# Up projection: the four weight sums of each tile on VectorE instead of GpSimd

**Trace summary.** The page is one execution under the profiler, slowest core; times in us unless marked ns, Lnnn a source line. Parts: engine busy times, 40 slices in busy tenths (PEclk is TensorE's granted clock), DMA queues, the critical chain, the costliest instruction groups (busy, mean ns, idle before and its releaser), DMA issues.

```text
span 1407.4 us, 22364 instructions
## 1 busy us (share of the span) xinstructions
PE 1308.3 (93%) x7871; PEld 1205.1 (86%) x7871; DVE 962.5 (68%) x1478; ACT 589.1 (42%) x1021; POOL 571.0 (41%) x432
## 2 busy tenths in 40 slices
PE   5899899889998799997899999999999999999995
PEld 3689899789988677897899999999999888788784
DVE  7565659673467688879877768677755655855846
ACT  5442124334345624454344444444434444343440
POOL 1002999333333121339566675766656610000000
PEclk9899999989999899999999999999999999999998
DMA  9432231463335432201231322223121496394771
GB/s 341 133 91 83 65 89 45 144 193 82 91 98 182 153 118 103 75 31 54 70 107 57 108 78 85 93 69 108 62 86 48 136 318 196 125 306 134 231 241 48
DMA packets 150412, 171.65 MB, mean 122 GB/s; under 512 B 9832, under 2 KB 109508, under 8 KB 150084
## 3 DMA queue, kind: packets, MB, share of 16 engines
q1 hardware_dynamic: 149854, 165.93, 37.2%
q0 software_dynamic: 288, 4.72, 0.8%
q10 hardware_dynamic: 197, 0.06, 0.0%
HBM read 142.88 MB, written 27.80 MB: 121 GB/s over the span
## 4 chain that ended last, share of the span: by engine, by line
PE 73%; DVE 13%; issue 4%; DMA 3%; ACT 3%; POOL 3%; SPq 0%; POOLq 0%; DVEq 0%; ACTq 0%
PE ps L1315 10%; PE ps L1313 10%; PE ps L1314 10%; PE ps L969 10%; PE ps L1349 6%; PE ps L1351 6%; PE ps L1350 6%; DVE qk L2346 2%; DVE aacc L2364 2%; PE ps L921 2%; DMA adaw<-in_w_ada 2%; PE ps L880 1%; PE ps L1189 1%; PE ps L1191 1%; PE ps L1190 1%
## 5 line engine op out<-in xcount | busy, mean ns | idle before, releaser
L2658 DVE SCALAR_TENSOR_TENSOR ps<-gs,taps,ps 128x945 f32<-128x945 f32 (+2 forms) x176 | 215.8, 1226 | 37.9 <-ACT ps L1736 32.4
L2036 POOL TENSOR_TENSOR rstd<-mv,neghalf 128x1 f32<-128x1 f32 x27 | 25.1, 931 | 340.1 <-DVE mv L2545 332.1
L969 PE MATMUL ps<-h1hi,whi 128*128 128x384 f32 x432 | 155.4, 360 | 0.0
L969 PE MATMUL ps<-h1lo,whi 128*128 128x384 f32 x432 | 147.9, 342 | 0.0
L969 PE MATMUL ps<-h1hi,wlo 128*128 128x384 f32 x432 | 147.8, 342 | 0.0
L1888 POOL TENSOR_TENSOR wlo<-raw,whi 128x512 fp32r<-128x512 f32 x50 | 74.3, 1488 | 76.3 <-ACT whi L1431 29.2
L1313 PE MATMUL ps<-thi,xhi 128*128 128x288 f32 x320 | 95.6, 299 | 4.3 <-issue 4.3
L1313 PE MATMUL ps<-thi,whi 128*128 128x288 f32 x320 | 94.2, 294 | 2.3 <-POOL wlo L1888 2.3
L1315 PE MATMUL ps<-thi,xlo 128*128 128x288 f32 x320 | 95.5, 298 | 0.0
L1314 PE MATMUL ps<-tlo,xhi 128*128 128x288 f32 x320 | 95.3, 298 | 0.0
L1315 PE MATMUL ps<-thi,wlo 128*128 128x288 f32 x320 | 94.4, 295 | 0.0
(11 more groups left out here) (404 smaller groups left out, 4022.1 us busy)
## 6 DMA issues: line engine op xcount, KB each, us to landing
raw<-in_w_down SPq DMA_DIRECT2D x132, 256.0 KB, 3.3
raw<-in_w_up SPq DMA_DIRECT2D x78, 256.0 KB, 3.3
u_rows<-ub SPq DMA_DIRECT2D x22, 576.0 KB, 2.9
ur<-u_rows SPq DMA_DIRECT2D x66, 192.0 KB, 3.5
adaw<-in_w_ada SPq DMA_DIRECT2D x24, 512.0 KB, 4.0
raw<-in_w_in SPq DMA_DIRECT2D x40, 256.0 KB, 4.2
adaw<-in_w_ada SPq DMA_DIRECT2D x8, 1024.0 KB, 10.9
Dm<-scan_rows SPq DMA_DIRECT2D x18, 256.0 KB, 4.6
```

The costliest lines, as they stand in the source:

```text
L969: last = mm(ps[:, bank, 0:GN], a[:, n % 2, k * P:(k + 1) * P], b[:, kk, grp(g)], start=(kk == 0 and a is whi and b is h1hi), stop=(kk == K ...
L2658: step(stt(a3[:, ro, co], g3[:, ri, ci], taps[:, tap:tap + 1], a3[:, ro, co], ALU.mult, ALU.add), 2 + m)
```

**Old kernel.**

| | before |
|---|---|
| time, median of 3 runs | 1409.03 us (1407.51 to 1412.31) |
| the profiled execution: time / span | 1409.17 us / 1407.4 us |
| mean granted TensorE clock | 0.968 |
| TensorE busy | 1308.3 us (93%) |
| VectorE busy | 962.5 us (68%) |
| ScalarE busy | 589.1 us (42%) |
| GpSimd busy | 571.0 us (41%) |
| chain that ended last | PE 73%, DVE 13%, issue 4%, DMA 3%, ACT 3%, POOL 3% |

**Task.**

```python
def conv_ffn(h, rows, cols, w_up, w_dw, b_dw, w_down):     # h: 1024 latent + 128 context tokens, 1024 wide
    up = h @ w_up                                            # w_up: 1024 x 5632
    a, g = jnp.split(up, 2, axis=-1)
    g4 = g.reshape(B, rows, cols, D_FF)
    g4 = lax.conv_general_dilated(g4, w_dw..., (1, 1), 'SAME', feature_group_count=D_FF)   # 3x3 depthwise
    g = g4.reshape(B, L, D_FF) + b_dw
    return (jax.nn.gelu(g) * a) @ w_down
```

**Modification.** GpSimd's function `s_sum` moves to VectorE with its waits. VectorE calls it twice behind a convolution and twice behind `u_make`, for the next tile; ahead of the loop three sums stand before the first convolution and one behind it. GpSimd keeps the low parts. The loads get two waits that the order of GpSimd's program gave before.

```diff
@@ SyncE, up_loads
-                for q in (2, 0):
-                    load_block(q, col, raw[:, q, :])
+                load_block(2, col, raw[:, 2, :])
+                sp.wait_ge(wlo_pool, s_lo(b, jj, 0))
+                load_block(0, col, raw[:, 0, :])
                 load_block(3, col, raw[:, 3, :] if jj % 2 else raw3b[:, :])
@@ SyncE, first loads of the down projection
+            sp.wait_ge(*lo_ready(U_DOWN - N_PROD))
             for q in (0, 2):
@@ GpSimd
-            def s_sum(b, jj, q):
...
             def ahead(b, jj):
                 for n in range(4):
-                    s_sum(b, jj, n)
                     s_low(b, jj, n)
@@ VectorE
+            def s_sum(b, jj, q):
+                def landed(slot):
+                    dve.wait_ge(raw_in[slot], 16 * N_BODY * b + 16 * (U_S // RAWN + jj + 1))
+                def formed(n):
+                    dve.wait_ge(wsum_ready, 4 * N_BODY * b + (V_0 + 4 * jj + n))
+                def raw_lo_done(n):
+                    dve.wait_ge(wlo_pool, s_lo(b, jj, n) - N_PROD)
+                a22 = raw3b[:, :] if jj % 2 else raw[:, 3, :]
+                if q == 0:
+                    landed(2)
+                    landed(3)
+                    raw_lo_done(1)
+                    args = (raw[:, 2, :], a22, ALU.add)
+                elif q == 1:
+                    landed(0)
+                    raw_lo_done(2)
+                    formed(1)
+                    args = (wsum[:, 0, :], raw[:, 0, :], ALU.subtract)
+                elif q == 2:
+                    raw_lo_done(4)
+                    args = (raw[:, 0, :], raw[:, 2, :], ALU.subtract)
+                else:
+                    landed(1)
+                    raw_lo_done(5)
+                    formed(2)
+                    args = (raw[:, 1, :], wsum[:, 1, :], ALU.subtract)
+                tt(wsum[:, q, :], *args).then_inc(wsum_ready, 1)
+            def next_sum(b, jj, q):
+                if jj < N_BODY - 1:
+                    s_sum(b, jj + 1, q)
+                else:
+                    s_sum(b + 1, 0, q)
-            def seven(b, jj, blk=None):
+            def seven(b, jj, blk=None, more=True):
                 conv(j + (N_PLAIN + jj - 1), 1 - par)
                 if blk is not None:
                     ada3(b, jj, blk)
+                if more:
+                    next_sum(b, jj, 0)
+                    next_sum(b, jj, 1)
                 dve.wait_ge(pe_unit, s_unit(b, jj, 4) + 1)
...
                 u_make(j + (N_PLAIN + jj - 1), 1 - par, 8 * j + (UO_0 + 16 * ((N_PLAIN + jj - 1) // 2)))
                 load_taps(i)
+                if more:
+                    next_sum(b, jj, 2)
+                    next_sum(b, jj, 3)
                 dve.wait_ge(pe_unit, s_unit(b, jj, 5) + 1)
...
             t_sum(0)
             t_sum(1)
             t_sum(3)
+            for q in range(3):
+                s_sum(0, 0, q)
             conv(0, 0)
+            s_sum(0, 0, 3)
             t_sum(2)
             u_make(0, 0, None)
...
             for jj in range(N_BODY):
-                seven(BODIES - 1, jj)
+                seven(BODIES - 1, jj, None, jj < N_BODY - 1)
```

**Outcome.** The edit cost 0.77% of the run time.

| | before | after |
|---|---|---|
| time, median (lowest to highest) | 1408.27 us (1405.0 to 1413.54), 6 runs | 1418.71 us (1416.96 to 1420.04), 6 runs |
| ratio after / before | | 1.0077, 95% interval 1.0054 to 1.0099 |
| profiled execution, span | 1407.4 us | 1417.4 us |
| mean granted TensorE clock | 0.968 | 0.964 |

What follows compares the result with a forecast made beforehand. TensorE bounds the steady part, VectorE the stage's start. Wait of 7 to 8 us, sums of 1.8 and 1.8 us, about 11 us, less 1 to 2 us of collisions: 1409 + 10.5 = 1419.5 us, range 1413 to 1426 us.

Steps and rivals of the forecast that it cites:

- That the tiles behind the first take the sums for nothing: Steady up projection: four sums cost VectorE 2.4 us per tile and fit in its 4.2 us of idle time.
- That GpSimd's relief buys nothing in these tiles: Steady up projection: less work on POOL (GpSimd) gains nothing, since TensorE never waits for it.
- The wait of 7 to 8 us for the load: Start of the stage, ahead of the first convolution: VectorE stands 7 to 8 us until slot 3's block lands.
- The three sums at 1.8 us: Ahead of the first convolution: three sums take VectorE 1.8 us, more where they collide with POOL's low part.
- The fourth sum and the two ahead of `val` at 1.8 us: Start of the stage: the fourth sum and the two next ones ahead of val add 1.8 us on VectorE.
- 1 to 2 us given back by fewer collisions: Start of the stage: POOL, with fewer operations, should give back 1 to 2 us of collisions with VectorE.
- Nothing behind takes up the delay: Behind the start of the stage: TensorE is full to the end, so the whole delay stays, 10.5 us.
- The way to a faster kernel: Start of the stage: collisions vanish, slot lands early, the 4.27 us wait shrinks; 1404 us; chance of faster 0.06.
- The way to a slower one: Every tile: sums collide with POOL and make VectorE the limit, near 1430 us; no chance of its own given.

**Why the prediction was right, and which of its terms was mis-sized.**

**The main cause.** The change puts three sums of the first seven-product tile ahead of VectorE's first convolution in this stage, and they need a weight block that lands 7 us after VectorE gets there. Behind that wait VectorE works without a gap up to the `val` addition of that tile, in which it adds two products, and TensorE's product 6, the last of the tile's seven, waits for that addition. From VectorE's first token sum (a sum of blocks of the tokens, 2304 wide) to the start of product 6, called the path here, it took 82.24 us instead of 70.46 us, 11.8 us more. TensorE is full for the rest of the up projection and never makes it up. The same sums put behind the convolution left the kernel at 1408.97 us, ratio 1.0017 to the kernel before with an interval that holds 1. With only the first tile's four sums on VectorE the ratio was 1.0071, with only the other tiles' 1.000. The wait alone, put into the kernel before, lengthened the path by 6.71 us; three additions alone, without a wait, by 2.17 us (their timed ratio, 1.0046, says more than that, and why stays open).

**That the tiles behind the first take the sums for nothing** held. TensorE ran 606 matmuls in 80 us before and after, a tile is 22.26 us in both, and VectorE's idle time ahead of `val` went from some 3.2 us in a steady tile to some 1.7 us. A sum was costed at 0.6 us and takes 0.68 us. The margin is thinner than these numbers say: with only the first tile's sums given back to GpSimd, one or two sums in each tile met a low part of GpSimd and took some 1.7 us, VectorE had no idle time ahead of `val`, and some 1.0 us was left before TensorE would have waited.

**That GpSimd's relief buys nothing in these tiles** held: 104 us less work there, with no wait of TensorE for it to shorten.

**The wait of 7 to 8 us for the load** held: 6.96 us of idle time in the profile, 7.05 us on the path. VectorE was ready 1.25 us later than in the trace before, and so was the load, since the whole stage began later.

**The three sums at 1.8 us** was the term mis-sized: they held VectorE for 5.18 us. The prediction had allowed "more where they collide" but put no number on it. The first one ran beside a 2304-wide low part of GpSimd (the subtraction that leaves what an operand's rounded high part lacks) and took 2.74 us. It ended at 648.65 us, 0.55 us after that low part (642.93 + 5.17 = 648.10), as if it had waited for its end and then run. The third, beside a 512-wide low part, took 1.78 us and ended 0.55 us after that one (651.17 and 650.62 us). The Trainium skill says in "SBUF — State Buffer", section "SBUF: two separate sides", that the port pair which VectorE and GpSimd share is an exclusive lock, held for the whole instruction, where VectorE reads two SBUF operands and GpSimd reads SBUF too. The trace agrees in both directions: 2.74 us instead of 0.69 us for the sum, and 3.59 us instead of 1.29 us for a GpSimd low part beside VectorE's token sums.

**The fourth sum and the two ahead of `val` at 1.8 us** held: 0.60 and 1.33 us.

**1 to 2 us given back by fewer collisions** held, and was a little low: 2.22 us, above all the two low parts of the token sums on VectorE, 7.20 us before and 5.01 us after.

**Nothing behind takes up the delay** held in the tiles behind, 22.26 us each as before, but not to the last microsecond: the path is 11.78 us longer, and the profiled spans differ by 10.0 us only. The stage began 1.25 us later in the trace after, which adds to the 11.78 us, and 3.0 us came back behind product 6 (724.3 us to the end before, 721.3 us after). Some 1.7 us of these are one tile that took 27.33 us before and 25.67 us after, as the granted clock fell in it before and not after (below); the other 1.3 us aren't assigned.

**The sum.** 1419.5 us was predicted and 1418.71 us measured, and that closeness is luck in part. The prediction's terms add up to 8.6 to 10.6 us, and it took 10.5 us, near their upper end. Against that stood 3.4 us too little for the three sums and nothing for the 3.0 us that came back behind product 6, and these two nearly cancelled. The way to a faster kernel that the prediction named (no collisions, the load landing early, the wait of product 6 shrinking, 1404 us) didn't come: the load landed no earlier in the stage, and product 6 waited 4.43 us instead of 4.27 us. The way to a slower one (VectorE as the limit in every tile, near 1430 us) didn't come either, with some 1.7 us of idle time left in a steady tile.

**What to carry to other kernels.**

Work moved to an engine with idle time is free only where that time lies; ask at each place whether the engine's next instruction is on somebody's path, and above all in the first pass, where there is no loop behind to hide a wait. An engine takes its instructions in order: here the convolution, which needed no load, stood behind sums that waited 6.96 us for one. Put such an instruction behind the work that is ready; that reordering alone gave back 10.3 us of the 11.8 us on the path. Cost a short two-operand VectorE instruction by what GpSimd runs at that moment, not by its own time.

**What the runs showed of the hardware that was not expected.**

The same 512-wide addition of VectorE took from 0.68 to 2.74 us, by what GpSimd was doing, and GpSimd's 512-wide low part from 1.29 to 3.59 us likewise. In five such cases, in four kernels, the slow addition ended 0.54 or 0.55 us after the GpSimd instruction that it met, so what it cost went by how much of that instruction was left.

The granted clock also differed in one place where the code does not. In the tile in which TensorE also runs 32 matmuls with two columns (from 1038.61 us before, from 1051.69 us after), the windows of the kernel before and then of the kernel after read (granted clock is the third number from the end):

```profile
1040.00:1045.00 5.00, 5.00 (x38) 5.00 (x38) 1.04 (x3) 0.00 (x0) 2.12 (x2) 0.85 0.61 201
1045.00:1050.00 5.00, 5.00 (x33) 5.00 (x32) 1.55 (x3) 2.04 (x3) 2.17 (x2) 0.80 0.26 76
```

```profile
1050.00:1055.00 5.00, 5.00 (x45) 5.00 (x44) 3.10 (x7) 1.79 (x3) 2.58 (x2) 1.00 0.03 14
1055.00:1060.00 5.00, 5.00 (x39) 5.00 (x40) 1.16 (x3) 1.20 (x3) 0.58 (x1) 1.00 0.89 261
```

Before, the clock fell for some of 10 us (mean 0.825, which is 1.75 us of them), after it stayed at full; the tile's times differ by 1.66 us. TensorE's code is the same in both. The clock also fell in this tile in the traces of four of the five experiments (mean 0.93 from 1035 to 1060 us, as before), and not in that of the wait alone (1.00). What made it fall in five of the seven executions is not shown.
